# Decays of a gated DeltaNet: row form on TensorE, column and mask on VectorE

## The diff under test

The row form (g broadcast, times U) is made once per tile, in bank 4, and serves both as the row part of the exponent and as the input of EG. The column part (negated) and the exponent of kdsc are made once per group of tiles, in a new projection unit gc, with two matmuls for up to four tiles; ScalarE copies the first with the sign turned (ngc) and takes the Exp of the second (kdsc). VectorE adds the column to the row form and takes the minimum with the mask, in four instructions, one per head, which write D2s to SBUF; ScalarE takes the Exp in place. The buffer ngcol and its instruction are gone. Steps get other places in AT.

```diff
 def pe_prep(q, k, d, step):
     if step == 'dec':
-        q.wait_ge(*S['soft_v'].at('ng', gi))
+        q.wait_ge(*S['soft_v'].at('g', gi))
         if d > 0:
             q.wait_ge(*S['pt'].at(d - 1, levels(d - 1)))
-            q.wait_ge(*S['yw'].at(d - 1, levels(d - 1)))
-        if d == SAMPLE:
-            q.wait_ge(*S['cs_in'].at())
-        U = C(k, 'U' + sfx)
-        mb = Cs(k, 'MB_s') if d == SAMPLE else Cb(k, 'MB_p')
-        e.matmul(bank(k, 4), lhsT=Cb(k, 'ident'), rhs=heads(mb), start=True, stop=False)
         for h in range(4):
-            e.matmul(k.ps[:, 4, hcol(h)], lhsT=bc(k.gcol[sl][:, i, h:h + 1], [128, 128]), rhs=U, start=False, stop=False)
-            x = e.matmul(k.ps[:, 4, hcol(h)], lhsT=U, rhs=bc(k.ngcol[sl][:, i, h:h + 1], [128, 128]), start=False, stop=(h == 3))
-        x.then_inc(*S['dec_mm'].by('e', d))
-        for h in range(4):
-            x = e.matmul(k.ps[:, 5, hcol(h)], lhsT=bc(k.gcol[sl][:, i, h:h + 1], [128, 128]), rhs=U, start=True, stop=True)
-        x.then_inc(*S['dec_mm'].by('g', d))
-        e.matmul(bank(k, 6, 4), lhsT=C(k, 'SL' + sfx), rhs=k.gcol[sl][:, i, :], start=True, stop=True).then_inc(*S['dec_mm'].by('k', d))
+            x = e.matmul(k.ps[:, 4, hcol(h)], lhsT=bc(k.gcol[sl][:, i, h:h + 1], [128, 128]), rhs=C(k, 'U' + sfx), start=True, stop=True)
+        x.then_inc(*S['dec_mm'].by(d))
     elif step == 'kkt':
-        q.wait_ge(*S['d2s'].at(d))
+        q.wait_ge(*S['dexp'].at(d))
         q.wait_ge(*S['eg'].at(d))
...
+    # pe_project, the new unit gc
+    if kind == 'gc':
+        g = k.gcol[gi % 2][:, 0:nt, :]
+        q.wait_ge(*S['soft_v'].at('g', gi))
+        wait_dense(q, k, u)
+        e.matmul(k.ps[:, b, 0:4 * nt], lhsT=C(k, 'U' + sfx), rhs=g, start=True, stop=True)
+        e.matmul(k.ps[:, b, 16:16 + 4 * nt], lhsT=C(k, 'SL' + sfx), rhs=g, start=True, stop=True).then_inc(*S['dense'].by(u))
...
+    # ScalarE, unit gc
+        e.activation(out=flat(k.ngc[sl][:, 0:nt, :]), in_=bank(k, u % 2, 4 * nt), func=AF.Copy, scale=-1.0)
+        x = e.activation(out=flat(k.kdsc[sl][:, 0:nt, :]), in_=k.ps[:, u % 2, 16:16 + 4 * nt], func=AF.Exp)
...
     # ScalarE, step dec
-        e.activation(out=k.D2s[:, :, :], in_=bank4(k, 4), func=AF.Exp).then_inc(*S['d2s'].by(d))
+        q.wait_ge(*S['dexp'].at(d))
+        e.activation(out=k.D2s[:, :, :], in_=k.D2s[:, :, :], func=AF.Exp).then_inc(*S['d2s'].by(d))
...
-        e.activation(out=k.EG[p][:, :, :], in_=bank4(k, 5), func=AF.Exp).then_inc(*S['eg'].by(d))
-        e.activation(out=k.kdsc[:, :], in_=bank(k, 6, 4), func=AF.Exp).then_inc(*S['kdsc'].by(d))
+        e.activation(out=k.EG[p][:, :, :], in_=bank4(k, 4), func=AF.Exp).then_inc(*S['eg'].by(d))
...
+    # VectorE, step dec
+        q.wait_ge(*S['dec_mm'].at(d))
+        q.wait_ge(*S['pe_free'].at(UNIT[('gc', gi)]))
+        if d > 0:
+            q.wait_ge(*S['lvl_mm'].at('y', d - 1, levels(d - 1)))
+        for h in range(4):
+            x = e.scalar_tensor_tensor(out=k.D2s[:, h, :], in0=k.ps[:, 4, hcol(h)], scalar=k.ngc[sl][:, i, h:h + 1], in1=mask,
+                                       op0=ALU.add, op1=ALU.min)
+        x.then_inc(*S['dexp'].by(d))
...
 AT = {
-    'scan': {'sx': 0.115, 's1': 0.249, 's2': 0.402, 'sv': 0.524, 'sk': 0.600, 'so': 0.864, 'sn': 1.003},
-    'prep': {'dec': -0.008, 'kkt': 0.045, 'ntr': 0.194, 'l1': 0.293, 'l2': 0.405, 'l3': 0.503, 'l4': 0.626, 'l5': 0.645, 'yl': 0.818},
-    'attention': {'a0': 0.021, 'b0': 0.241, 'c0': 0.380, 'a1': 0.497, 'b1': 0.626, 'c1': 0.740, 'od': 0.929},
+    'scan': {'sx': 0.127, 's1': 0.249, 's2': 0.402, 'sv': 0.523, 'sk': 0.600, 'so': 0.784, 'sn': 1.003},
+    'prep': {'dec': -0.008, 'kkt': 0.050, 'ntr': 0.216, 'l1': 0.302, 'l2': 0.405, 'l3': 0.503, 'l4': 0.609, 'l5': 0.645, 'yl': 0.818},
+    'attention': {'a0': 0.011, 'b0': 0.241, 'c0': 0.380, 'a1': 0.497, 'b1': 0.626, 'c1': 0.748, 'od': 0.863},
 }
-PROJECT_SHIFT = 0.081
+PROJECT_SHIFT = -0.015
```

More of the change, by code:

```diff
@@ L265, in declare @@
     k.gcol = [r.put('gcol%d' % i, [4, 4], F32) for i in range(2)]
-    k.ngcol = [r.put('ngcol%d' % i, [4, 4], F32) for i in range(2)]
+    k.ngc = [r.put('ngc%d' % i, [4, 4], F32) for i in range(2)]
     k.beta = [r.put('beta%d' % i, [4, 4], F32) for i in range(2)]
@@ L272, in declare @@
     k.cs = r.put('cs', [len(CS_NAMES), 128], BF16)
-    k.kdsc, k.nmax, k.rden = r.put('kdsc', [4], F32), r.put('nmax', [8], F32), r.put('rden', [8], F32)
+    k.kdsc = [r.put('kdsc%d' % i, [4, 4], F32) for i in range(2)]
+    k.nmax, k.rden = r.put('nmax', [8], F32), r.put('rden', [8], F32)
     k.negA = r.put('negA', [4], F32)
@@ L371, in declare @@
     for name in (
-            'small_exp', 'sq', 'root', 'sg', 'ssq2', 'pe_free', 'stc', 'silu', 'l2ln', 'rn', 'soft_a', 'd2s', 'eg', 'kdsc', 'nt',
-            'pt', 'xs', 'x1', 'sbf', 'osq', 'oln', 'orn', 'p_exp', 'ptA', 'oa', 'kct', 'sgate',
+            'small_exp', 'sq', 'root', 'sg', 'ssq2', 'pe_free', 'stc', 'silu', 'l2ln', 'rn', 'soft_a', 'd2s', 'eg', 'nt',
+            'pt', 'xs', 'x1', 'sbf', 'osq', 'oln', 'orn', 'p_exp', 'ptA', 'oa', 'kct', 'sgate', 'dexp',
             'negA', 'sinks', 'recip', 'hb', 'hT', 'actT', 'r_sum', 'post', 'soft_v', 'spec', 'conv_s', 'conv', 'kqv', 'nn',
@@ L424, in proj_units @@
     out += [('pq', gi, c) for c in range(4)] + [('tm', gi, i) for i in range(len(MIX_GROUPS[gi]))] + [('soft', gi)]
-    out += [('l2', gi, h) for h in range(4)]
+    out += [('l2', gi, h) for h in range(4)] + [('gc', gi)]
     out += [('conv', gi, b) for b in range(4)] + [('silu', gi, 'q')]
@@ L443, in levels @@
     return 2 if d == SAMPLE else 5
-DENSE = ('pk', 'pq', 'tm', 'conv', 'pz', 'l2', 'spec', 'sct')
+DENSE = ('pk', 'pq', 'tm', 'conv', 'pz', 'l2', 'gc', 'spec', 'sct')
 AT = {
[3 rows of a table removed]
[3 rows of a table added]
 }
-PROJECT_SHIFT = 0.081
+PROJECT_SHIFT = -0.015
 def mixer_plan():
@@ L469, in mixer_plan @@
         if gi == 4:
-            u.remove(('soft', 4))
-            u.append(('soft', 4))
+            for last in (('soft', 4), ('gc', 4)):
+                u.remove(last)
+                u.append(last)
         w = 2 if gi == 4 else 4
@@ L711, in pe_project @@
         return
+    if kind == 'gc':
+        sfx = '_s' if gi == 4 else '_p'
+        g = k.gcol[gi % 2][:, 0:nt, :]
[3 more added lines that the diff above has]
+        e.matmul(k.ps[:, b, 16:16 + 4 * nt], lhsT=C(k, 'SL' + sfx), rhs=g, start=True, stop=True).then_inc(*S['dense'].by(u))
+        return
     q.wait_ge(*S['hB_in%d' % (gi % 2)].at(gi))
@@ L758, in pe_attention @@
         elif g == 1:
-            q.wait_ge(*S['spec'].at(NDENSE - 1))
-            q.wait_ge(*S['spec'].at(NDENSE - 2))
+            q.wait_ge(*S['spec'].at(UNIT[('spec', 4, 0, 3)]))
+            q.wait_ge(*S['pe_free'].at(UNIT[('gc', 4)]))
         if d < SAMPLE:
@@ L883, in pe_prep @@
         q.wait_ge(*S['nn'].at(d))
-        q.wait_ge(*S['kdsc'].at(d))
+        if d > 0:
+            q.wait_ge(*S['yw'].at(d - 1, levels(d - 1)))
         for h in range(4):
@@ L1262, in act_project @@
         x = e.activation(out=k.acc[:, ch % 4, 0:T], in_=src, func=AF.Copy, scale=k.convw[:, ch, 3:4])
+    elif kind == 'gc':
+        if gi >= 2:
+            q.wait_ge(*S['dexp'].at(last_of(gi - 2)))
+            q.wait_ge(*S['kdec'].at(last_of(gi - 2)))
+        e.activation(out=flat(k.ngc[sl][:, 0:nt, :]), in_=bank(k, u % 2, 4 * nt), func=AF.Copy, scale=-1.0)
+        x = e.activation(out=flat(k.kdsc[sl][:, 0:nt, :]), in_=k.ps[:, u % 2, 16:16 + 4 * nt], func=AF.Exp)
     elif kind == 'pz':
@@ L1319, in act_step @@
     if step == 'dec':
-        q.wait_ge(*S['dec_mm'].at('e', d))
-        if d > 0:
-            q.wait_ge(*S['lvl_mm'].at('y', d - 1, levels(d - 1)))
-        e.activation(out=k.D2s[:, :, :], in_=bank4(k, 4), func=AF.Exp).then_inc(*S['d2s'].by(d))
-        q.wait_ge(*S['dec_mm'].at('g', d))
+        q.wait_ge(*S['dexp'].at(d))
+        e.activation(out=k.D2s[:, :, :], in_=k.D2s[:, :, :], func=AF.Exp).then_inc(*S['d2s'].by(d))
         if d >= 2:
@@ L1327, in act_step @@
             q.wait_ge(*S['tmps'].at(d - 2))
-        e.activation(out=k.EG[p][:, :, :], in_=bank4(k, 5), func=AF.Exp).then_inc(*S['eg'].by(d))
-        q.wait_ge(*S['dec_mm'].at('k', d))
-        if d > 0:
-            q.wait_ge(*S['kdec'].at(d - 1))
-        e.activation(out=k.kdsc[:, :], in_=bank(k, 6, 4), func=AF.Exp).then_inc(*S['kdsc'].by(d))
+        e.activation(out=k.EG[p][:, :, :], in_=bank4(k, 4), func=AF.Exp).then_inc(*S['eg'].by(d))
     elif step == 'ntr':
@@ L1634, in dve_soft @@
     if gi >= 2:
-        q.wait_ge(*S['dec_mm'].at('k', last_of(gi - 2)))
+        q.wait_ge(*S['dec_mm'].at(last_of(gi - 2)))
+        q.wait_ge(*S['dense'].at(UNIT[('gc', gi - 2)]))
     e.tensor_tensor(out=k.gcol[sl][:, 0:nt, :], in0=k.sp[:, 0:nt, 0:4], in1=bc(k.negA[:, :].unsqueeze(1), [128, nt, 4]),
                     op=ALU.mult).then_inc(*S['soft_v'].by('g', gi))
-    q.wait_ge(*S['soft_v'].at('g', gi))
```

(18 more changed lines are left out.)

## The program it belongs to

```python
gc = jnp.cumsum(g, axis=-1)
incl = jnp.tril(jnp.ones((c, c), bool))
decay = jnp.exp(jnp.where(incl, gc[..., :, None] - gc[..., None, :], -jnp.inf))
k_beta = k * beta[..., None]
m = jnp.where(strict, jnp.einsum('...id,...jd->...ij', k_beta, k) * decay, 0.0)
...
rhs = jnp.concatenate([k_beta * jnp.exp(gc)[..., None], v * beta[..., None]], axis=-1)
sol = lax.linalg.triangular_solve(a, rhs, left_side=True, lower=True, unit_diagonal=True)
qk = jnp.einsum('...id,...jd->...ij', q, k) * decay
q_dec = q * jnp.exp(gc)[..., None]
k_dec = k * jnp.exp(gc[..., -1:] - gc)[..., None]
```

## Where the time went without the edit

| | before |
|---|---|
| median of 3 runs | 2032.02 us (2030.86 to 2033.13) |
| profiled execution, span | 2020.4 us (slowest of 8 cores; 2010.7 to 2020.4) |
| PE busy | 1834.4 us (91%) |
| PE weight loads busy | 1058.9 us (52%) |
| DVE busy | 784.6 us (39%) |
| ACT busy | 800.6 us (40%) |
| POOL busy | 398.9 us (20%) |
| chain that ended last | PE 77%, DVE 6%, issue 6%, ACT 5%, DMA 3% |

### Profiler output for the unedited kernel

The page is one execution under the profiler, slowest core; times in us unless marked ns, Lnnn a source line. Parts: engine busy times, 40 slices in busy tenths (PEclk is TensorE's granted clock), DMA queues, the critical chain, the costliest instruction groups (busy, mean ns, idle before and its releaser), DMA issues.

```text
span 2020.4 us, 38354 instructions; the slowest of 8 cores (2010.7 to 2020.4 us)
## 1 busy us (share of the span) xinstructions
PE 1834.4 (91%) x14267; PEld 1058.9 (52%) x14267; DVE 784.6 (39%) x1413; ACT 800.6 (40%) x1590; POOL 398.9 (20%) x456
## 2 busy tenths in 40 slices
PE   5999989999868889889898876899999999999997
PEld 2444445555424656556666665555444444555553
DVE  2223232332245566575564645334432222222221
ACT  2324233423255566566564533244442132233221
POOL 1000010101122322322323334333341010101001
PEclk9999999999979999999898887899999999999999
DMA  8972050307210000000004173883489020202011
GB/s 155 190 165 100 11 144 22 108 13 161 83 51 22 9 7 28 12 7 15 10 7 44 49 135 103 200 225 127 119 190 212 20 94 21 95 21 94 23 42 42
DMA packets 66012, 160.55 MB, mean 79 GB/s; under 512 B 15395, under 2 KB 33315, under 8 KB 60806
## 3 DMA queue, kind: packets, MB, share of 16 engines
q1 hardware_dynamic: 48886, 107.12, 16.1%
q0 software_dynamic: 16944, 50.97, 15.6%
HBM read 168.37 MB, written 42.65 MB: 104 GB/s over the span
## 4 chain that ended last, share of the span: by engine, by line
PE 77%; DVE 6%; issue 6%; ACT 5%; DMA 3%; POOL 1%; DVEq 0%; SPq 0%; ACTq 0%; POOLq 0%; another core or an unknown queue 0%
PE ps L607 15%; PE ps L610 15%; PE ps L664 11%; PE ps L736 5%; PE ps L1099 5%; PE ps L573 3%; PE ps L1144 3%; PE ps L1106 2%; PE ps L906 2%; PE ps L936 1%; DVE acc L1608 1%; DMA Xr<-x_p 1%; PE ps L911 1%; PE ps L527 1%; DMA obC<-ob_d 1%
## 5 line engine op out<-in xcount | busy, mean ns | idle before, releaser
L607 PE MATMUL ps<-hT,wup 128*128 128x384 bf16 (+1 forms) x1760 | 362.3, 349 | 14.0 <-DMA wup<-w_up 6.6
L610 PE MATMUL ps<-hT,wup 128*128 128x384 bf16 (+1 forms) x1760 | 360.5, 348 | 0.0
L1543 DVE TENSOR_TENSOR actT<-ps,sg 128x384 bf16<-128x384 f32 (+1 forms) x220 | 134.1, 611 | 480.3 <-PE ps L610 414.8
L1885 POOL TENSOR_TENSOR Xr<-Xr,tmp 128x1024 f32<-128x1024 f32 x51 | 119.7, 2348 | 979.3 <-DVE tmp L1512 941.6
L1210 ACT ACTIVATE sg<-ps 128x384 bf16<-128x384 f32 (+1 forms) x220 | 117.0, 533 | 420.0 <-PE ps L607 416.6
L607 PEld LDWEIGHTS ps<-hT,wup 128*128 128x128 bf16 x1760 | 172.1, 98 | 166.9 <-issue 18.9
L664 PE MATMUL ps<-wdn,actT 128*128 128x512 bf16 x1144 | 251.0, 379 | 8.2 <-DVE actT L1543 8.2
L610 PEld LDWEIGHTS ps<-hT,wup 128*128 128x128 bf16 x1760 | 172.6, 98 | 152.5 <-issue 2.0
L736 PE MATMUL ps<-hB,wfm 128*128 128x512 bf16 (+1 forms) x840 | 181.2, 365 | 17.4 <-ACT acc L1262 7.6
L664 PEld LDWEIGHTS ps<-wdn,actT 128*128 128x128 bf16 x1144 | 110.6, 98 | 140.4 <-issue 11.2
L1193 ACT ACTIVATE junk<-ps 128x512 bf16<-128x512 f32 x102 | 60.8, 596 | 246.6 <-PE ps L664 160.9
(11 more groups left out here) (258 smaller groups left out, 2501.2 us busy)
## 6 DMA issues: line engine op xcount, KB each, us to landing
wup<-w_up POOLq DMA_DIRECT2D x22, 1024.0 KB, 21.5
x_d<-Xr SPq DMA_DIRECT2D x34, 512.0 KB, 4.7
Xr<-x_d SPq DMA_DIRECT2D x34, 512.0 KB, 4.5
Xr<-x_p SPq DMA_DIRECT2D x18, 512.0 KB, 5.1
Xn<-x_d SPq DMA_DIRECT2D x17, 512.0 KB, 5.1
y_p<-Xr SPq DMA_DIRECT2D x16, 512.0 KB, 2.7
Xn<-x_p SPq DMA_DIRECT2D x14, 512.0 KB, 6.7
wdn<-w_down POOLq DMA_DIRECT2D x4, 1536.0 KB, 61.9
```

The lines of the kernel that those rows point to most:

```text
L607: x = e.matmul(bank(k, b, T), lhsT=k.wup[:, j, 0, c, :], rhs=k.hT[:, c, 0:T], start=(c == 0), stop=(c == 7))
L610: x = e.matmul(bank(k, b + 1, T), lhsT=k.wup[:, j, 1, c, :], rhs=k.hT[:, c, 0:T], start=(c == 0), stop=(c == 7))
L1543: e.tensor_tensor(out=k.actT[:, j, 0:T], in0=bank(k, (i % 3) * 2 + 1, T), in1=k.sg[i % 2][:, 0:T], op=ALU.mult).then_inc(*S['actT'].by(w, ...
L1885: e.tensor_tensor(out=k.Xs4[s], in0=k.Xs4[s], in1=normed(k, ph, n), op=ALU.add).then_inc(*S['x_add'].by(ph, n))
```

## Expected

TensorE was taken to bound the mixer: 37 us saved, less 2.5 for the unit gc and 10 of stall, make about 24 us off 2032, so 2008 us, 1995 to 2025 in 8 of 10 cases.

## Timing with the edit

Run time went up by 0.56%.

| | before | after |
|---|---|---|
| median, 6 runs each | 2032.4 us (2027.14 to 2038.51) | 2042.88 us (2039.51 to 2045.48) |
| ratio | | 1.0056, 95% interval 1.0043 to 1.0069 |
| profiled execution, slowest core | 2020.4 us | 2040.3 us |
| median core of die 0, die 1 | 2016.5, 2014.2 us | 2031.3, 2035.0 us |

The account below looks back on a forecast made before the run.

Parts of the forecast that it names:

- TensorE bounds the mixer and 34.5 us of its work go: Mixer, TensorE's queue: 2.15 us go per tile, 37 us over 17 tiles; the new unit gc puts 2.5 us back.
- Four VectorE instructions of 0.3 to 0.4 us per tile, with room for them: VectorE, per tile: four new instructions over 128x128, 1.4 us per tile together, for which VectorE has room in sum.
- The chain row form, VectorE, Exp, Exp costs about 10 us of waiting: Before kkt: data at 5.0 us, kkt at about 4.2; a 0.8 us stall with a table load, some 10 us in all.
- VectorE is free when the row form is ready: Between row form and Exp: the chain's estimate counts 1.5 us for VectorE and no wait behind its earlier work.
- One projection unit still stands between dec and kkt: Between dec and kkt: the order of steps changes little, one projection unit still stands before kkt; no time given.
- The clock stays as it is: TensorE's clock in the mixer: the prediction has no term for a change of it.
- The way to the slower side: kkt and the levels behind it: VectorE late behind long instructions, stall 3.5 us per tile, about 2054 us; slower had 0.07.

## Review

### Why the prediction was wrong

The prediction was 24 us faster; the kernel became 10.5 us slower (2032.4 to 2042.88 us). Mixer here is the time of a core from its first projection matmul to its first merge matmul, as a mean of the 8 cores in one profiled execution; it went from 717.5 to 731.1 us. The forecast of -24.5 us misses these +13.6 us by 38.1: 3.2 in the work saved, 12.9 in idle time and 22.0 in TensorE's clock.

- **TensorE bounds the mixer and 34.5 us of its work go.** Right, a little too high. TensorE's work, counted at full clock, fell by 31.3 us. It is also worth its time: in a kernel with the new decays, all steps and units at the places of the kernel before, and the saved matmuls put back unused ahead of the row form, leaving these matmuls out again took the mixer from 758.7 to 729.1 us, 29.6 us less.
- **Four VectorE instructions of 0.3 to 0.4 us per tile, with room for them.** Right. They take 344 ns each, and four such instructions added to the kernel before, with nobody waiting for them, made it no slower (ratio 0.9965).
- **The chain row form, VectorE, Exp, Exp costs about 10 us of waiting.** This step failed in its size. It came from one tile: data 5.0 us after the step's start, TensorE at kkt after 4.2. As means over the tiles these are about right, 5.1 and 4.4 us; one tile doesn't stand for all. On the slowest core TensorE was at kkt before 4.2 us in 8 of the 17 tiles, and in four the second Exp ended only 6.4 to 7.8 us after the start, with VectorE or ScalarE still at earlier work. At kkt the wait for Exp rose from 1.2 to 19.9 us (means of the cores), and TensorE's idle time in the mixer by 22.9 us. The forecast also had no wait at the new unit gc, where TensorE waits 3.8 us once for g.
- **VectorE is free when the row form is ready.** True in 12 of 17 tiles on the slowest core, where it began within 0.25 us. In one tile the row form was ready at 743.06, VectorE began at 746.19, and kkt started at 749.94 after 4.51 us of idle TensorE; but ScalarE was busy until 747.16 there itself. VectorE's lateness accounts for an estimated 3 of the 20.2 us at kkt on that core.
- **One projection unit still stands between dec and kkt.** Wrong for some tiles, as in that one: the unit gc changes how units are dealt to tiles. Put right in the changed kernel at the places of before, it lowered the wait for Exp at kkt from 19.8 to 12.2 us but not the time (2040.93 and 2043.21 us, 1.0074 and 1.0056 of the kernel before), so this step isn't what decided.
- **The clock stays as it is.** It wasn't in the sum at all: a term put at nothing without a reason, and the largest part of the miss. TensorE ran at 1.2 GHz for 181.2 us of the mixer instead of 134.7, which cost 22.0 us by an estimate (half of the busy time at that clock). In the tile named above the clock fell during the 4.51 us wait, and the next eight projection matmuls took 3.26 us, where the same work took 1.89 us right after.
- **The way to the slower side**, VectorE late behind the convolution and kkt stalled by 3.5 us per tile, was right in that kkt stalls, by 1.2 us per tile. Its mechanism is the smaller part, as said. Its 2054 us fits 16 tiles; over the 17 tiles of the rest of the sum it is 2057.

**The main cause** is that kkt now waits for a longer chain of engines (row form, VectorE, Exp, Exp), which TensorE doesn't cover with other work, so that it idles and runs at the lower clock for longer. Shown by two kernels with the new decays, the places and units of the kernel before and the same TensorE work, the saved matmuls put back once ahead of the row form and once behind it, where they run during the chain: 2062.02 against 2042.88 us, 1.0189 and 1.0079 of the kernel before. As a sum over the mixer: from the kernel before to the new decays with all matmuls back ahead of the row form +41.2 us (717.5 to 758.7), of which 22.0 vanish when the same matmuls cover the chain; leaving the matmuls out -29.6; the new dealing and places +2.0. That makes the measured +13.6.

**What stays open** is the other 19.2 us of the 41.2: 6.5 us of idle time and 13.1 us lost to the clock. At kkt 4.1 us of waiting are left, and at the unit gc, which no run tried alone, 4.8 us. Letting Exp wait for one tiny VectorE instruction, in the kernel before, cost 9.8 us of mixer, all by more time at 1.2 GHz at the same idle time, though only about 4 us of the time (ratio 1.002). Why the clock is granted less where the idle time is the same, no run separates. Nor did any run put the Exp of EG, which needs nothing of VectorE, ahead of the one that does; kkt would then wait for a shorter chain.

### What to carry to other kernels

Work that leaves the busiest engine is a gain only if the chain that replaces it is covered. Measure the new chain in every tile and not in a typical one, with each engine's real turn behind earlier work in its queue, and look for other work of the busy engine to stand between its ends. Ask of each edge whether it is data, a buffer, or only the order in a queue. And where TensorE's clock moves between two levels, put it into the sum: in the changed kernel each microsecond of new idle time came with about one more lost to the clock (22.9 and 22.0 us), but with one tiny VectorE instruction that Exp waits for, added to the kernel before, the clock cost rose (51.4 to 62.3 us) at no more idle time.

A change of the step list can lose time even if it adds no work: the new places cost the old decays 0.88% and the new ones nothing clear. Judge a change of durations at the old places and at new ones before naming the part that hurts.

### What the runs showed of the hardware

- TensorE's clock reacts to how work is spread, with the same matmuls and about the same idle time: 134.7, 153.4 and 119.1 us at 1.2 GHz, in one profiled execution each, in the kernel before (idle 119.1 us), with one tiny VectorE instruction that Exp waits for (idle 118.2 us), and with four VectorE instructions that nobody waits for (idle 121.7 us). The last made the kernel 0.35% faster by adding work; I have no explanation that a run would bear out.
- An Exp of 128x512 took 629 ns from SBUF to SBUF in fp32, and 597 ns from PSUM before the change.
